# The first two chunks of a two-layer decoder kernel, interleaved by quarter of the memory tokens

## The chip, the cores and the metric

The kernel runs on one core of one Trainium2 chip. The metric is the device time of one execution in microseconds (us); the time before is a median of three runs. A core has a matrix engine (TensorE, PE in the rows; PEld is its weight load), a vector engine (VectorE, DVE), a scalar engine (ScalarE, ACT), GpSimd (POOL) and SyncE (SP), which issues nearly all transfers of this kernel. The engines run programs of their own and meet at semaphores.

## The reference, cut to what matters

Two decoder layers over 256 positions of width 2048. Each layer mixes, then attends to 256 memory tokens with four heads. What the change touches is the very first work of the program, the projection of the normalised memory onto keys and values of layer 0:

```python
def rms_norm(x, g):
    xf = x.astype(jnp.float32)
    y = xf * lax.rsqrt(jnp.mean(xf * xf, axis=-1, keepdims=True) + EPS)
    return (y * g.astype(jnp.float32)).astype(x.dtype)

def cross_attention(h, m, wq, wkv, wo):
    B, S, _ = h.shape
    M = m.shape[1]
    q = (h @ wq).reshape(B, S, XA_HEADS, XA_HEAD_DIM)
    k, v = jnp.split(m @ wkv, 2, axis=-1)
...
        hm = rms_norm(mem, norm_mem_g[l])
        x = x + cross_attention(hx, hm, xa_wq[l], xa_wkv[l], xa_wo[l])
```

## The kernel before, in words

**Chunks and pieces.** Every weight matrix has 2048 rows (16 k tiles of 128) and is worked off in chunks of 256 columns, 136 chunks in all, numbered in the order of the program. Chunks 0 to 7 are the keys of layer 0, 8 to 15 its values. A chunk is cut into NP = 4 pieces, each a quarter of the rows (KP = 4 k tiles, 512 KB of weights). A piece passes through four hands. SP loads it into one of the four slots of `raw` (the slot is the piece's number in its chunk). ACT makes the rounded high part (`split_hi`, into `wpair[..., 0, :]`), DVE the remainder as low part (`split_lo`, into `wpair[..., 1, :]`), and PE multiplies: per k tile two matmuls with 512 columns (high weights against both parts of the activations) and two with 256 (low weights against the high part). The slot of `raw` is free for the next load when DVE has made the low part (`lo_ready`), the slot of `wpair` when PE has done the piece (`piece_done`).

**The operand.** For the first chunks the activations are the memory tokens `xkT`, loaded in four quarters of 512 KB (`load_memory`), scaled by the norm's gain `mem0` (a column of `par`, loaded by ACT's queue) and split into `ypair` the same way: ACT makes the high parts (`features_hi`), DVE the low parts (`features_lo`). The first quarter is shared: DVE makes two of its four high parts.

**The norm.** The factor 1/sqrt(mean of squares) is applied to the results, not to the operand. ACT squares the memory quarter by quarter (`squares`, into `scratch`), DVE adds the quarters up (`add_squares`, L884, then `fold_squares`, L889 and L892, into `acc`), and PE sums over partitions with a matmul against ones (`stats`, L286 and L288). DVE and ACT then make the factor (`rs_step`, `rs_root`).

**Banks.** Chunks use two pairs of PSUM banks in turn. PE may start chunk c + 2 when DVE has reduced chunk c out of its banks (`take`, a TENSOR_REDUCE on L861, which increments `evac_done`); DVE multiplies the result by the norm's factor into `xkT` (`keys`, L897).

**Order.** There is no scheduler: each engine's order is the order in which its block is written. In `slot(c, steps)` an engine converts the four pieces of chunk c + 1, and the steps stand at the piece after which they run. ACT takes the four squares in `slot(0)`, one behind each conversion of chunk 1, DVE adds them there in the same way, and PE's `stats` stands in chunk 1 behind its second piece. Ahead of all this PE runs nine matmuls on zeros (L402).

Of the kernel before, what the change touches and what calls it, by code (L numbers as in the profile page):

```python
# [71 lines left out]
def build(nc, x, mem, params, consts, inv_count, pool_w, w_in_even, w_out_even, w_in_odd, w_out_odd,  # L72
          xa_wq, xa_wkv, xa_wo, out, stop=None):
    with ExitStack() as ctx:
# [37 lines left out]
        def view(off, *shape):  # L112
# [45 lines left out]
        evac_done = sem("evac_done")  # L158
        xpair_ready = sem("xpair_ready")
        ypair_ready = sem("ypair_ready")  # L160
        names = """in_sq in_added in_hi first_hi zero_ready tile_done tile_x xt_done eps_ready acc_ready acc_zero stats_done rs_raw rs_root rs_ready mem_keys
            lb_a lb_b lb_c lb_d lb_ready prod_ready cs_ready diff_ready diff_scaled mixed_ready pool_g pool_sig_ready pool_gs pool_mm pool_y
            y_hi hg_logit hg_sig hg_f0 hg_f1 hg_logf hg_bcum hg_exps hg_d hg_kexp hg_keys hg_ktr hg_kcopy hg_values
            hg_u hg_state hg_query hg_scores hg_scores_m hg_omm hg_osq hg_otr hg_r0 hg_r1 hg_gate hg_gsig hg_gg0 hg_gg1 hg_y0 hg_y1
# [17 lines left out]
        @block.sync  # L182
        def _(sp):
            def load_chunk(c, w, col):
                for p in range(NP):
                    sp.wait_ge(lo_ready, c * 4 + (p + 1))
                    sp.dma_start(raw[:, p], w[:, KP * p:KP * (p + 1), bass.ds(col, CH)]).then_inc(raw_in[p], 16)

            def plain(c0, w, n_chunks, first=0):
                with sp.Fori(first, n_chunks // 2, 1) as it:  # L190
                    for j in range(2):
                        load_chunk(it * 2 + (c0 + j), w, it * (2 * CH) + j * CH)

            def wide(c0, w):
                for e in range(4):
                    for half in range(2):
                        for p in range(NP):
                            c, k = c0 + 8 + 2 * e + half, 8 * half + 2 * p
                            sp.wait_ge(lo_ready, c * 4 + (p + 1))
                            sp.dma_start(raw[:, p].rearrange("p (a b) n -> p a (b n)", a=2),  # L200
                                         w[:, k:k + 2, D + e * 2 * CH:D + (e + 1) * 2 * CH]).then_inc(raw_in[p], 16)

            def load_memory(p):
                sp.dma_start(xkT[:, KP * p:KP * (p + 1), :], mem[:, KP * p:KP * (p + 1), :]).then_inc(mem_in[p], 16)

            def load_piece(c, p, w, col):
                sp.wait_ge(lo_ready, c * 4 + (p + 1))
                sp.dma_start(raw[:, p], w[:, KP * p:KP * (p + 1), col:col + CH]).then_inc(raw_in[p], 16)

            for p in range(NP):  # L210
                load_memory(p)
                load_piece(0, p, W_kv[0], 0)
            for p in range(NP):
                load_piece(1, p, W_kv[0], 1 * CH)
                if p == 1:
                    sp.dma_start(cst[:], consts).then_inc(const_in, 16)
            for p in range(NP):
                load_piece(2, p, W_kv[0], 2 * CH)
                sp.dma_start(xT[:, KP * p:KP * (p + 1), :], x[:, KP * p:KP * (p + 1), :]).then_inc(x_in, 16)
            for p in range(NP):  # L220
                load_piece(3, p, W_kv[0], 3 * CH)
            plain(C_KV0, W_kv[0], 8, first=2)
            wide(C_KV0, W_kv[0])
            sp.wait_ge(s["acc_ready"], 2)
            sp.dma_start(pool_inv, inv_count).then_inc(pool_in, 16)
            sp.dma_start(pool_wt, pool_w[0].rearrange("g (t p) d -> p (g t) d", p=P)).then_inc(pool_in, 16)
            plain(C_POOL, W_ine, 8)
            with sp.Fori(0, 4, 1) as it:
                for j, base in enumerate((3, 4, 2, 5)):
# [24 lines left out]
        def _(pe):  # L254
# [37 lines left out]
            def kv(c0, first=0, ready=None):  # L292
                with pe.Fori(first, 4, 1) as it:
                    for j in range(2):
                        chunk(it * 2 + (c0 + j), j, ypair, "T", ready if j == 0 else None)
                for e in range(4):
                    for half in range(2):
                        for p in range(NP):
                            wide_piece(c0 + 8 + 2 * e + half, e, half, p)
# [100 lines left out]
            pe.wait_ge(s["zero_ready"], 1)  # L400
            for n in range(9):
                mm(ps[:, 7, 0:S], sq[:, 0, 0:P], sq[:, 1, :], start=True, stop=True, skip_group_check=True)  # L402
            chunk(0, 0, ypair, "T", (ypair_ready, 0))
            chunk(1, 1, ypair, "T", hooks=((1, lambda: (
                pe.wait_ge(const_in, 16),
                stats(1, columns=True))),))
            kv(C_KV0, first=1)

            for c in range(C_POOL, C_GATE):
                if c == C_POOL:  # L410
# [162 lines left out]
        def _(act):  # L573
# [20 lines left out]
                fn(in_sq[:, p, :], src[:, KP * p:KP * (p + 1), :].rearrange("p k n -> p (k n)"),  # L594
                   ACT.Square).then_inc(s["in_sq"], 1)

            def features_hi(dst, src, gain, p, n=KP):
                for k in range(KP * p, KP * p + n):
                    last = fn(dst[:, k, 0, :], src[:, k, :], ACT.Copy, scale=prm(gain, k, 1))
                last.then_inc(s["in_hi"], 1)  # L600

            def out_stage(c0, heads=None, pair=True, steps=(), after=None):
                def hi(it, j):
# [59 lines left out]
            act.wait_ge(s["eps_ready"], 1)  # L663
            fn(xa_sum[:, 0:1], eps, ACT.Copy)
            act.wait_ge(par_in, 16)
            for p in range(NP):
                act.wait_ge(mem_in[p], 16)
                features_hi(ypair, xkT, "mem0", p, KP // 2 if p == 0 else KP)
                split_hi(0, p)

            slot(0, tuple((p, lambda p=p: squares(xkT, p)) for p in range(NP)))

            def bounds():
                act.wait_ge(s["lb_a"], 2)
# [160 lines left out]
        def _(dve):  # L835
# [36 lines left out]
                dve.wait_ge(s["rs_ready"], n)  # L872

            def features_lo(dst, src, gain, p, hi0, done):
                dve.wait_ge(s["in_hi"], hi0 + p + 1)
                for k in range(KP * p, KP * (p + 1)):
                    last = v.scalar_tensor_tensor(dst[:, k, 1, :], src[:, k, :], prm(gain, k, 1),
                                                  dst[:, k, 0, :].bitcast(F32), ALU.mult, ALU.subtract)
                last.then_inc(done, 2)
# [141 lines left out]
            for k in range(KP // 2, KP):
                last = v.tensor_scalar(ypair[:, k, 0, :], xkT[:, k, :], prm("mem0", k, 1), None, ALU.mult)
            last.then_inc(s["first_hi"], 1)
            dve.wait_ge(s["first_hi"], 1)
            for k in (2, 3, 0, 1):
                if k == 0:
                    dve.wait_ge(s["in_hi"], 1)
                last = v.scalar_tensor_tensor(ypair[:, k, 1, :], xkT[:, k, :], prm("mem0", k, 1),
                                              ypair[:, k, 0, :].bitcast(F32), ALU.mult, ALU.subtract)
            last.then_inc(ypair_ready, 2)  # L1030
# [387 lines left out]
```

## Time and profile before

| | |
|---|---|
| median of three runs (lowest, highest) | 1649.04 us (1648.74, 1649.05) |
| span of the profiled execution, first to last instruction | 1647.2 us |
| difference between that median and that span | 1.84 us |
| PE busy in the span | 1633.7 us (99%) |
| DVE, ACT, POOL busy | 70%, 48%, 11% |
| moved from and to memory | 180 GB/s over the span |

The profile comes from an execution of its own. Its span runs from the first to the last instruction; the time of a run is 1.84 us longer than that, which lies ahead of the first and behind the last instruction. The changed program differs from this one in the first 60 us or so alone.

### The profile page before, as it was taken

How to read it: one execution, taken by the hardware profiler on the slowest of the kernel's cores; microseconds unless marked ns; L12 is line 12 of the kernel's file. 1: busy time of each engine (PE TensorE's matmuls, PEld its weight loads, DVE VectorE, ACT ScalarE, POOL GpSimd, SP SyncE). 2: the span in 40 equal slices, each digit the busy share in tenths (PEclk: the TensorE clock that was granted, in tenths of full speed). 3: DMA queues.
4: the chain of work that ended last, by engine and by line, in shares of the span. 5: the costliest groups of instructions: out<-in, count | busy, mean ns of one | idle time of the engine just before them, and what ended most of it. 6: DMA issues, size and time to landing. Idle time of an engine off the chain costs nothing.

```text
span 1647.2 us, 25993 instructions
## 1 busy us (share of the span) xinstructions
PE 1633.7 (99%) x9492; PEld 1424.3 (86%) x9492; DVE 1154.7 (70%) x1269; ACT 796.1 (48%) x939; POOL 183.8 (11%) x126
## 2 busy tenths in 40 slices
PE   8999999999999999999999999999999999999998
PEld 7888888888888888988888888888888888888887
DVE  8855597777776777767765557767667777677664
ACT  6633434465554455445433345555555554455433
POOL 0000060000004310043100000000000003400043
PEclk9999999999999999999999999999999999999999
DMA  9666755555556554457666665556555556555363
GB/s 311 200 192 192 230 179 167 179 169 163 166 166 190 185 173 142 149 171 232 189 186 196 193 182 175 168 165 189 158 186 182 175 174 187 179 171 158 116 204 115
DMA packets 274680, 296.58 MB, mean 180 GB/s; under 512 B 9024, under 2 KB 255936, under 8 KB 274624
## 3 DMA queue, kind: packets, MB, share of 16 engines
q1 hardware_dynamic: 274480, 295.73, 58.3%
q8 instruction: 38, 0.62, 0.2%
q14 instruction: 18, 0.15, 0.0%
q10 hardware_dynamic: 144, 0.07, 0.0%
HBM read 293.68 MB, written 2.10 MB: 180 GB/s over the span
## 4 chain that ended last, share of the span: by engine, by line
PE 96%; DVE 2%; DMA 1%; ACT 1%; issue 1%; DVEq 0%; SPq 0%; ACTq 0%
PE ps L266 53%; PE ps L269 26%; PE ps L309 11%; PE ps L383 1%; PE ps L364 1%; DMA raw<-xa_wkv 1%; DVE wpair L842 1%; PE ps L509 0%; PE ps L524 0%; PE ps L423 0%; PE ps L516 0%; PE ps L374 0%; PE ps L446 0%; PE ps L478 0%; PE ps L473 0%
## 5 line engine op out<-in xcount | busy, mean ns | idle before, releaser
L842 DVE TENSOR_TENSOR wpair<-raw,wpair 128x1024 fp32r<-128x1024 f32 x544 | 700.8, 1301 | 306.0 <-ACT wpair L579 303.2
L579 ACT ACTIVATE wpair<-raw 128x1024 fp32r<-128x1024 f32 x544 | 574.5, 1059 | 698.1 <-PE ps L269 583.2
L266 PE MATMUL ps<-xpair,wpair 128*128 128x512 f32 x1920 | 607.6, 398 | 1.0 <-DVE xv L910 1.0
L266 PE MATMUL ps<-ypair,wpair 128*128 128x512 f32 x1528 | 481.1, 396 | 2.9 <-DVE wpair L842 2.9
L269 PEld LDWEIGHTS ps<-xpair,wpair 128*128 128x128 f32 x1920 | 361.0, 188 | 84.8
L269 PE MATMUL ps<-xpair,wpair 128*128 128x256 f32 x1920 | 378.1, 278 | 0.0
L269 PEld LDWEIGHTS ps<-ypair,wpair 128*128 128x128 f32 x1528 | 287.3, 188 | 67.5
L269 PE MATMUL ps<-ypair,wpair 128*128 128x256 f32 x1528 | 300.6, 278 | 0.0
L266 PEld LDWEIGHTS ps<-xpair,wpair 128*128 128x128 f32 x1920 | 293.1, 189 | 2.9 <-issue 2.0
L266 PEld LDWEIGHTS ps<-ypair,wpair 128*128 128x128 f32 x1528 | 232.6, 189 | 3.9 <-issue 3.2
L309 PE MATMUL ps<-wpair,ypair 128*128 128x512 f32 x768 | 174.5, 389 | 0.0
L309 PEld LDWEIGHTS ps<-wpair,ypair 128*128 128x128 f32 x768 | 144.1, 188 | 29.8
L1324 POOL TENSOR_TENSOR scratch<-xT,par 128x512 f32 (+1 forms) x24 | 42.3, 1764 | 825.1 <-DVE xT L996 825.1
L861 DVE TENSOR_REDUCE tmp<-ps 128x512 f32<-128x1024 f32 x88 | 107.5, 1222 | 31.2 <-PE ps L269 31.0
L266 PE MATMUL ps<-wpair,xpair 128*128 128x512 f32 x384 | 122.4, 400 | 0.0
L269 PEld LDWEIGHTS ps<-wpair,xpair 128*128 128x128 f32 x384 | 72.2, 188 | 17.0
L269 PE MATMUL ps<-wpair,xpair 128*128 128x256 f32 x384 | 75.6, 278 | 0.0
L266 PEld LDWEIGHTS ps<-wpair,xpair 128*128 128x128 f32 x384 | 59.1, 189 | 0.4
L1310 POOL TENSOR_TENSOR acc<-acc,sq 128x512 f32<-128x512 f32 x31 | 54.7, 1764 | 2.4
L1000 DVE TENSOR_TENSOR xpair<-scratch,xpair 128x512 f32 (+1 forms) x24 | 17.9, 745 | 42.3 <-ACT xpair L607 42.3
L607 ACT ACTIVATE xpair<-scratch 128x512 f32 (+1 forms) x24 | 15.2, 633 | 66.1 <-POOL scratch L1324 66.1
L994 DVE TENSOR_TENSOR xT<-ps,xT 128x512 f32 (+1 forms) x31 | 21.4, 690 | 24.7 <-PE ps L269 24.7
(186 smaller groups left out, 908.2 us busy)
## 6 DMA issues: line engine op xcount, KB each, us to landing
raw<-xa_wkv SPq DMA_DIRECT2D x128, 512.0 KB, 4.5
raw<-w_in_odd SPq DMA_DIRECT2D x128, 512.0 KB, 3.9
raw<-w_in_even SPq DMA_DIRECT2D x96, 512.0 KB, 3.7
raw<-xa_wq SPq DMA_DIRECT2D x64, 512.0 KB, 3.5
raw<-xa_wo SPq DMA_DIRECT2D x64, 512.0 KB, 3.6
raw<-w_out_even SPq DMA_DIRECT2D x32, 512.0 KB, 4.1
raw<-w_out_odd SPq DMA_DIRECT2D x32, 512.0 KB, 4.2
xkT<-mem SPq DMA_DIRECT2D x8, 512.0 KB, 6.8
```

Of the source, the lines that this page charges most:

```text
L266: mm(ps[:, 2 * parity + j, :], still[:, k, 0, j * P:(j + 1) * P], move[:, k].rearrange("p h n -> p (h n)"), start=(k == 0), stop=False)
L269: last = mm(ps[:, 2 * parity + j, S:2 * S], still[:, k, 1, j * P:(j + 1) * P], move[:, k, 0], start=False, stop=(k == KT - 1))
L309: last = mm(ps[:, 2 * (e % 2) + r, :].rearrange("p (b n) -> p b n", b=2), ypair[:, k, x_part, r * P:(r + 1) * P], wpair[:, KP * p + 2 * a: ...
L364: last = mm(ps[:, 4, r * S:(r + 1) * S], xq_qp[:, k, q_part, r * P:(r + 1) * P], ypair[:, bass.ds(h * 4 + k, 1), k_part, :].rearrange("p a ...
L383: last = mm(ps[:, 6 + b // 2, (b % 2) * S:(b % 2 + 1) * S], xq_v[:, m, v_part, b * P:(b + 1) * P], xq_pt[:, m, p_part, :], start=(m == 0 a ...
L579: fn(wpair[:, KP * p:KP * (p + 1), 0, :], raw[:, p], ACT.Copy).then_inc(hi_ready, 1)
L842: v.tensor_tensor(wpair[:, kp, 1, :], raw[:, p], wpair[:, kp, 0, :].bitcast(F32), ALU.subtract).then_inc(lo_ready, 1)
L861: v.tensor_reduce(dst, ps[:, 2 * parity:2 * parity + 2, :].rearrange("p j (h n) -> p j n h", h=2), AX.X, ALU.add).then_inc(evac_done, 1)
L994: v.tensor_tensor(xT[:, blk, :], both[:, :, 0], xT[:, blk, :], ALU.add).then_inc(s["x_half"], 1)
L1000: v.tensor_tensor(xpair[:, bass.ds(it * 4 + 2 * j, 2), 1, :], out_xg, xpair[:, bass.ds(it * 4 + 2 * j, 2), 0, :].bitcast(F32), ALU.subtrac ...
L1310: ins = g.tensor_tensor(acc[:], acc[:], sq[:], ALU.add)
L1324: g.tensor_tensor(dst, xT[:, blk, :], gb, ALU.mult).then_inc(s["xg_ready"], 1)
```

## The change

PE no longer does chunk 0 and then chunk 1. It does a piece of chunk 0 and the same piece of chunk 1 for each quarter of the memory: eight pieces i = 2q + j, for quarter q and chunk j. SP's loads, ACT's and DVE's conversions follow that order. The first quarter and the first piece of weights come in two halves each, with semaphores of their own, and PE may start on the first half. The memory's squares stand behind the conversions on ACT, the sums on DVE stand behind the low part of the first piece of chunk 2, and PE takes `stats` in chunk 2 behind its second piece. DVE reduces chunk 0 (`first_take(0)`) behind the low part of the second piece of chunk 2, and chunk 1 behind that of the third; the multiplication by the norm's factor follows in `slot(2)`.

```diff
@@ SP
-            for p in range(NP):
-                load_memory(p)
-                load_piece(0, p, W_kv[0], 0)
-            for p in range(NP):
-                load_piece(1, p, W_kv[0], 1 * CH)
-                if p == 1:
-                    sp.dma_start(cst[:], consts).then_inc(const_in, 16)
+            def load_first(i):
+                q, j = i // 2, i % 2
+                sp.wait_ge(lo_ready, i + 1)
+                sp.dma_start(raw[:, i % NP], W_kv[0][:, KP * q:KP * (q + 1), j * CH:(j + 1) * CH]).then_inc(raw_in[i % NP], 16)
+
+            for k, mem_sem, raw_sem in ((0, s["mem_half"], s["raw_half"]), (KP // 2, mem_in[0], raw_in[0])):
+                sp.dma_start(xkT[:, k:k + KP // 2, :], mem[:, k:k + KP // 2, :]).then_inc(mem_sem, 16)
+                sp.dma_start(raw[:, 0, k:k + KP // 2, :], W_kv[0][:, k:k + KP // 2, 0:CH]).then_inc(raw_sem, 16)
+            load_first(1)
+            for q in range(1, NP):
+                load_memory(q)
+                load_first(2 * q)
+                load_first(2 * q + 1)
+            sp.dma_start(cst[:], consts).then_inc(const_in, 16)
@@ PE
-            chunk(0, 0, ypair, "T", (ypair_ready, 0))
-            chunk(1, 1, ypair, "T", hooks=((1, lambda: (
+            for i in range(2 * NP):
+                q, j, w = i // 2, i % 2, KP * (i % NP)
+                if i == 0:
+                    pe.wait_ge(s["lo_half"], 1)
+                    pe.wait_ge(ypair_ready, 1)
+                for kk in range(KP):
+                    k = KP * q + kk
+                    if kk == (KP // 2 if i == 0 else 0):
+                        pe.wait_ge(lo_ready, i + 5)
+                        pe.wait_ge(ypair_ready, 2 * (q + 1))
...
+                last.then_inc(piece_done, 1)
+            chunk(2, 0, ypair, "T", hooks=((1, lambda: (
                 pe.wait_ge(const_in, 16),
                 stats(1, columns=True))),))
-            kv(C_KV0, first=1)
+            chunk(3, 1, ypair, "T")
+            kv(C_KV0, first=2)
@@ ACT
-            for p in range(NP):
-                act.wait_ge(mem_in[p], 16)
-                features_hi(ypair, xkT, "mem0", p, KP // 2 if p == 0 else KP)
-                split_hi(0, p)
-
-            slot(0, tuple((p, lambda p=p: squares(xkT, p)) for p in range(NP)))
+            for k, mem_sem, raw_sem in ((0, s["mem_half"], s["raw_half"]), (KP // 2, mem_in[0], raw_in[0])):
+                act.wait_ge(mem_sem, 16)
+                fn(ypair[:, k, 0, :], xkT[:, k, :], ACT.Copy, scale=prm("mem0", k, 1)).then_inc(s["in_hi"], 1)
+                act.wait_ge(raw_sem, 16)
+                half = fn(wpair[:, k:k + KP // 2, 0, :], raw[:, 0, k:k + KP // 2, :], ACT.Copy)
+                half.then_inc(hi_ready if k else s["hi_half"], 1)
+            split_hi(0, 1)
+            for q in range(1, NP):
+                act.wait_ge(mem_in[q], 16)
+                features_hi(ypair, xkT, "mem0", q)
+                split_hi(q // 2, 2 * q % NP)
+                split_hi(q // 2, 2 * q % NP + 1)
+                squares(xkT, q - 1)
+            squares(xkT, NP - 1)
...
-            slot(1, ((0, lambda: rs_root(1, mrs)),))
-            slot(2)
+            slot(1)
+            slot(2, ((1, lambda: rs_root(1, mrs)),))
@@ DVE
-            dve.wait_ge(mem_in[0], 16)
...
-            split_lo(0, 0)
-            for p in range(1, NP):
-                features_lo(ypair, xkT, "mem0", p, 0, ypair_ready)
-                split_lo(0, p)
+            for n, (k, mem_sem) in enumerate(((0, s["mem_half"]), (KP // 2, mem_in[0]))):
+                dve.wait_ge(mem_sem, 16)
+                v.tensor_scalar(ypair[:, k + 1, 0, :], xkT[:, k + 1, :], prm("mem0", k + 1, 1), None,
+                                ALU.mult).then_inc(s["first_hi"], 1)
...
+                half.then_inc(lo_ready if n else s["lo_half"], 1)
+            split_lo(0, 1)
+            for q in range(1, NP):
+                features_lo(ypair, xkT, "mem0", q, 0, ypair_ready)
+                split_lo(q // 2, 2 * q % NP)
+                split_lo(q // 2, 2 * q % NP + 1)
...
-            slot(0, sums(0))
-            slot(1, ((0, lambda: rs_step(1, mrs)), (0, keys(0, 0, 0)), (END, keys(0, 0, 1))))
-            slot(2, ((END, keys(0, 1, 0)),))
+            def first_take(j):
+                dve.wait_ge(piece_done, 11 + j)
+                v.tensor_reduce(tmp[:, j], ps[:, 2 * j:2 * j + 2, :].rearrange("p j (h n) -> p j n h", h=2),
+                                AX.X, ALU.add).then_inc(evac_done, 1)
+
+            def first_keys(j):
+                v.tensor_tensor(xkT[:, 2 * j:2 * j + 2, :], tmp[:, j], mrs_row2, ALU.mult).then_inc(s["mem_keys"], 1)
+
+            split_lo(2, 0)
+            for _, work in sums(0):
+                work()
+            split_lo(2, 1)
+            first_take(0)
+            split_lo(2, 2)
+            first_take(1)
+            split_lo(2, 3)
+            dve.wait_ge(evac_done, 4)
+            slot(2, ((1, lambda: rs_step(1, mrs)), (1, lambda: first_keys(0)), (2, lambda: first_keys(1)),
+                     (END, lambda: dve.wait_ge(s["mem_keys"], 2)), (END, keys(0, 1, 0))))
```

On the vector engine, behind the last quarter's low parts, the kernel before has this order (`wpair<-raw` is a low part of weights, `scratch` holds the squares, the last row reduces chunk 0):

```order
L842 TENSOR_TENSOR wpair<-raw,wpair 128x4x256 [waits hi_ready] x3
L884 TENSOR_TENSOR scratch<-scratch 128x1024 [waits in_sq]
L842 TENSOR_TENSOR wpair<-raw,wpair 128x4x256 [waits hi_ready,in_added]
L884 TENSOR_TENSOR scratch<-scratch 128x1024 [waits in_sq]
L842 TENSOR_TENSOR wpair<-raw,wpair 128x4x256 [waits hi_ready,in_added]
L884 TENSOR_TENSOR scratch<-scratch 128x1024 [waits in_sq]
L889 TENSOR_TENSOR scratch<-scratch 128x512 [waits in_added]
L892 TENSOR_TENSOR acc<-scratch 128x256 [waits in_added]
L842 TENSOR_TENSOR wpair<-raw,wpair 128x4x256 [waits hi_ready]
L869 TENSOR_SCALAR mrs<-ps 128x258 [waits stats_done]
L871 RECIPROCAL mrs<-mrs 128x258 [waits rs_root]
L861 TENSOR_REDUCE tmp<-ps 128x512 [waits piece_done,rs_ready]
```

In the changed kernel the same place reads so, from the low parts of pieces i = 6 and 7 and of chunk 2's first piece (the three of the first row) to the reduction of chunk 0 and of chunk 1:

```order
L875 TENSOR_TENSOR wpair<-raw,wpair 128x4x256 [waits hi_ready] x3
L918 TENSOR_TENSOR scratch<-scratch 128x1024 [waits in_sq]
L918 TENSOR_TENSOR scratch<-scratch 128x1024 [waits in_sq,in_added] x2
L923 TENSOR_TENSOR scratch<-scratch 128x512 [waits in_added]
L926 TENSOR_TENSOR acc<-scratch 128x256 [waits in_added]
L875 TENSOR_TENSOR wpair<-raw,wpair 128x4x256 [waits hi_ready]
L1082 TENSOR_REDUCE tmp<-ps 128x512 [waits piece_done]
L875 TENSOR_TENSOR wpair<-raw,wpair 128x4x256 [waits hi_ready]
L1082 TENSOR_REDUCE tmp<-ps 128x512 [waits piece_done]
```

The three additions no longer alternate with low parts; they and the two folds stand in one run between the first and the second low part of chunk 2, and the reduction of chunk 0 stands two rows behind them and no longer waits for the norm's factor.

On the scalar engine the kernel before reads so from the last quarter of the memory on, up to the second of four squares (`scratch<-xkT` is a square, `ypair<-xkT` a high part of the memory, `wpair<-raw` one of weights):

```order
L599 ACTIVATE ypair<-xkT,par 128x256 [waits mem_in3]
L599 ACTIVATE ypair<-xkT,par 128x256 x3
L579 ACTIVATE wpair<-raw 128x4x256 [waits piece_done,raw_in3]
L579 ACTIVATE wpair<-raw 128x4x256 [waits piece_done,raw_in0]
L594 ACTIVATE scratch<-xkT 128x1024
L579 ACTIVATE wpair<-raw 128x4x256 [waits piece_done,raw_in1]
L594 ACTIVATE scratch<-xkT 128x1024
```

In the changed kernel, from the last quarter on:

```order
L623 ACTIVATE ypair<-xkT,par 128x256 [waits mem_in3]
L623 ACTIVATE ypair<-xkT,par 128x256 x3
L603 ACTIVATE wpair<-raw 128x4x256 [waits piece_done,raw_in2]
L603 ACTIVATE wpair<-raw 128x4x256 [waits piece_done,raw_in3]
L618 ACTIVATE scratch<-xkT 128x1024 x2
L603 ACTIVATE wpair<-raw 128x4x256 [waits piece_done,raw_in0]
L603 ACTIVATE wpair<-raw 128x4x256 [waits piece_done,raw_in1]
```

Two conversions now stand behind each quarter, and the last two squares stand together ahead of the conversion of chunk 2's first piece, the last but one row.

## Rows read from the trace of the kernel before

**Rows 1.** Who waited for whom on PE: us in total, times, longest.
```profile
PE ps L266 <- DVE wpair L842: 2.9, 3, 1.4
```

**Rows 2.** PE in order of time: start us, us, what, idle before and its releaser.
```profile
1.49 6.29 PE L402 MATMUL ps<-sq 128*128 128x256 f32 x18 [1.49 <-DVE sq L1016]
9.22 0.70 PE L266 MATMUL ps<-ypair,wpair 128*128 128x512 f32 x2 [1.45 <-DVE wpair L842]
10.00 0.63 PE L266 MATMUL ps<-ypair,wpair 128*128 128x512 f32 x2
...
12.70 0.74 PE L266 MATMUL ps<-ypair,wpair 128*128 128x512 f32 x2 [0.45 <-DVE wpair L842]
...
26.51 0.40 PE L269 MATMUL ps<-ypair,wpair 128*128 128x256 f32 x2
28.16 0.67 PE L286 MATMUL ps<-acc,cst 128*128 128x256 f32 x2 [1.26 <-DVE acc L892]
...
29.03 0.70 PE L266 MATMUL ps<-ypair,wpair 128*128 128x512 f32 x2
...
34.69 0.63 PE L266 MATMUL ps<-ypair,wpair 128*128 128x512 f32 x2
```

**Rows 3.** ACT in order of time, same columns.
```profile
5.54 0.91 ACT L599 ACTIVATE ypair<-xkT,par 128x256 fp32r<-128x256 f32 x2 [2.85 <-DMA par<-params]
6.81 1.06 ACT L579 ACTIVATE wpair<-raw 128x1024 fp32r<-128x1024 f32 x1 [0.36 <-DMA raw<-xa_wkv]
8.09 1.71 ACT L599 ACTIVATE ypair<-xkT,par 128x256 fp32r<-128x256 f32 x4 [0.23 <-DMA xkT<-mem]
9.71 1.05 ACT L579 ACTIVATE wpair<-raw 128x1024 fp32r<-128x1024 f32 x1
...
16.68 1.06 ACT L579 ACTIVATE wpair<-raw 128x1024 fp32r<-128x1024 f32 x1 [0.35 <-DMA raw<-xa_wkv]
17.64 1.04 ACT L594 ACTIVATE scratch<-xkT 128x1024 f32<-128x1024 f32 x1
18.59 1.04 ACT L579 ACTIVATE wpair<-raw 128x1024 fp32r<-128x1024 f32 x1
...
25.76 1.06 ACT L579 ACTIVATE wpair<-raw 128x1024 fp32r<-128x1024 f32 x1 [0.94 <-DMA raw<-xa_wkv]
```

**Rows 4.** DVE in order of time, same columns.
```profile
6.19 1.67 DVE L1028 SCALAR_TENSOR_TENSOR ypair<-xkT,par,ypair 128x256 fp32r<-128x256 f32 x4
7.90 1.23 DVE L842 TENSOR_TENSOR wpair<-raw,wpair 128x1024 fp32r<-128x1024 f32 x1
...
19.67 1.23 DVE L842 TENSOR_TENSOR wpair<-raw,wpair 128x1024 fp32r<-128x1024 f32 x1 [0.31 <-ACT wpair L579]
20.81 1.22 DVE L884 TENSOR_TENSOR scratch<-scratch 128x1024 f32<-128x1024 f32 x1
22.07 1.23 DVE L842 TENSOR_TENSOR wpair<-raw,wpair 128x1024 fp32r<-128x1024 f32 x1
...
26.87 0.69 DVE L889 TENSOR_TENSOR scratch<-scratch 128x512 f32<-128x512 f32 x1
27.59 0.42 DVE L892 TENSOR_TENSOR acc<-scratch 128x256 f32<-128x256 f32 x1
27.93 1.22 DVE L842 TENSOR_TENSOR wpair<-raw,wpair 128x1024 fp32r<-128x1024 f32 x1
...
31.93 1.22 DVE L861 TENSOR_REDUCE tmp<-ps 128x512 f32<-128x1024 f32 x1
```

**Rows 5.** Busy time by stretch: us; PE, PEld, DVE, ACT, POOL; PEclk, DMA share, GB/s.
```profile
1.00:5.80 4.80, 4.31 (x10) 3.50 (x11) 0.70 (x2) 1.75 (x3) 0.00 (x0) 1.00 0.80 225
5.90:7.70 1.80, 1.80 (x9) 1.33 (x7) 1.76 (x5) 1.44 (x3) 0.00 (x0) 1.00 1.04 401
1641.10:1644.10 3.00, 0.00 (x0) 0.00 (x0) 1.05 (x2) 0.74 (x2) 0.00 (x0) 1.00 1.01 403
1644.50:1647.00 2.50, 0.00 (x0) 0.00 (x0) 0.00 (x0) 0.00 (x0) 0.00 (x0) 0.50 0.71 279
46.00:1630.00 1584.00, 1581.33 (x9197) 1.00 0.58 177
```

More of the change, by code:

```diff
@@ L160, in build @@
         ypair_ready = sem("ypair_ready")
-        names = """in_sq in_added in_hi first_hi zero_ready tile_done tile_x xt_done eps_ready acc_ready acc_zero stats_done rs_raw rs_root rs_ready mem_keys
+        names = """mem_half raw_half hi_half lo_half in_sq in_added in_hi first_hi zero_ready tile_done tile_x xt_done eps_ready acc_ready acc_zero stats_done rs_raw rs_root rs_ready mem_keys
             lb_a lb_b lb_c lb_d lb_ready prod_ready cs_ready diff_ready diff_scaled mixed_ready pool_g pool_sig_ready pool_gs pool_mm pool_y
@@ L402, in _ @@
                 mm(ps[:, 7, 0:S], sq[:, 0, 0:P], sq[:, 1, :], start=True, stop=True, skip_group_check=True)
-            chunk(0, 0, ypair, "T", (ypair_ready, 0))
-            chunk(1, 1, ypair, "T", hooks=((1, lambda: (
+            for i in range(2 * NP):
[8 more added lines that the diff above has]
+                        pe.wait_ge(ypair_ready, 2 * (q + 1))
+                    for t in range(2):
+                        mm(ps[:, 2 * j + t, :], wpair[:, w + kk, 0, t * P:(t + 1) * P],
+                           ypair[:, k].rearrange("p h n -> p (h n)"), start=(k == 0), stop=False)
+                    for t in range(2):
+                        last = mm(ps[:, 2 * j + t, S:2 * S], wpair[:, w + kk, 1, t * P:(t + 1) * P], ypair[:, k, 0],
+                                  start=False, stop=(k == KT - 1))
+                last.then_inc(piece_done, 1)
+            chunk(2, 0, ypair, "T", hooks=((1, lambda: (
                 pe.wait_ge(const_in, 16),
                 stats(1, columns=True))),))
-            kv(C_KV0, first=1)
+            chunk(3, 1, ypair, "T")
+            kv(C_KV0, first=2)
             for c in range(C_POOL, C_GATE):
@@ L595, in squares, with features_hi @@
                    ACT.Square).then_inc(s["in_sq"], 1)
-            def features_hi(dst, src, gain, p, n=KP):
-                for k in range(KP * p, KP * p + n):
+            def features_hi(dst, src, gain, p):
+                for k in range(KP * p, KP * p + KP):
                     last = fn(dst[:, k, 0, :], src[:, k, :], ACT.Copy, scale=prm(gain, k, 1))
-                last.then_inc(s["in_hi"], 1)
+                    if k % 2:
+                        last.then_inc(s["in_hi"], 1)
             def out_stage(c0, heads=None, pair=True, steps=(), after=None):
@@ L874, in features_lo @@
             def features_lo(dst, src, gain, p, hi0, done):
-                dve.wait_ge(s["in_hi"], hi0 + p + 1)
                 for k in range(KP * p, KP * (p + 1)):
+                    if k % 2 == 0:
+                        dve.wait_ge(s["in_hi"], 2 * hi0 + k // 2 + 1)
                     last = v.scalar_tensor_tensor(dst[:, k, 1, :], src[:, k, :], prm(gain, k, 1),
@@ L1019, in _ @@
             dve.wait_ge(par_in, 16)
-            dve.wait_ge(mem_in[0], 16)
[L1021 to L1030, printed above, removed]
-            split_lo(0, 0)
-            for p in range(1, NP):
-                features_lo(ypair, xkT, "mem0", p, 0, ypair_ready)
-                split_lo(0, p)
+            for n, (k, mem_sem) in enumerate(((0, s["mem_half"]), (KP // 2, mem_in[0]))):
+                dve.wait_ge(mem_sem, 16)
+                v.tensor_scalar(ypair[:, k + 1, 0, :], xkT[:, k + 1, :], prm("mem0", k + 1, 1), None,
+                                ALU.mult).then_inc(s["first_hi"], 1)
+                dve.wait_ge(s["in_hi"], n + 1)
+                dve.wait_ge(s["first_hi"], n + 1)
+                for m in (k, k + 1):
+                    last = v.scalar_tensor_tensor(ypair[:, m, 1, :], xkT[:, m, :], prm("mem0", m, 1),
+                                                  ypair[:, m, 0, :].bitcast(F32), ALU.mult, ALU.subtract)
+                last.then_inc(ypair_ready, 1)
+                dve.wait_ge(hi_ready if n else s["hi_half"], 1)
+                half = v.tensor_tensor(wpair[:, k:k + KP // 2, 1, :], raw[:, 0, k:k + KP // 2, :],
+                                       wpair[:, k:k + KP // 2, 0, :].bitcast(F32), ALU.subtract)
+                half.then_inc(lo_ready if n else s["lo_half"], 1)
[4 more added lines that the diff above has]
+                split_lo(q // 2, 2 * q % NP + 1)
             def x_lo(p):
```

## The prediction

> **What bounds the kernel now.** The busy share says PE, and the views by stretch say where there is anything left to win. From 46 to 1630 us PE is busy 1581.33 of 1584 us [rows 5]: the change does not touch that part and nothing can be had there. The view of waits [rows 1] names one wait of size, for a low part of weights, 2.9 us in three waits. PE in order of time [rows 2] shows what the beginning costs. Nine matmuls on zeros run to 1.49 + 6.29 = 7.78. The first real one starts at 9.22, 1.45 late. At 12.70 it waits 0.45 for the second piece. At 26.51 + 0.40 = 26.91 it reaches the sums for the norm, which it gets at 28.16. The next real matmul starts at 29.03, so `stats` costs 29.03 - 28.16 = 0.87 of PE's time, wait aside. Chunk 2 starts at 34.69. That last number is what everything is set against: behind it both kernels have the same work for PE, except that in the changed one `stats` is still to come.
>
> PE's own pace: eight k tiles from 29.03 to 34.69, the first 10.00 - 9.22 = 0.78 after a stop, the others (34.69 - 29.03 - 0.78) / 7 = 0.70. A piece is four, 2.79.
>
> Then ACT [rows 3] for the pace of transfers and conversions. Its waits for transfers date them. By 6.81 the first two blocks of 512 KB are there (memory and weights); the load that ends its wait at 16.68 is the ninth block. So a block takes (16.68 - 6.81) / 7 = 1.41 us, the two sizes of row mixed. Steps on ACT, from start to start: four high parts of the memory 9.71 - 8.09 = 1.62, a conversion 17.64 - 16.68 = 0.96, a square 18.59 - 17.64 = 0.95.
>
> Last DVE [rows 4]: a low part and what follows it 20.81 - 19.67 = 1.14; an addition, whose follower waits for its end, 22.07 - 20.81 = 1.26; the first fold 27.59 - 26.87 = 0.72, the second 27.93 - 27.59 = 0.34; a reduction 1.22. From the low part's end at 7.90 + 1.23 = 9.13 to PE's start at 9.22 is 0.09.
>
> **The start.** The halves can bring PE's first matmul forward only to 7.78, because the nine on zeros stand ahead of it in PE's order. Are they ready by then? The gain's column `par` landed at 5.54 [rows 3]. The halves do not delay it; I leave it there. One high part on ACT, then two low parts on DVE at about 0.4 each (1.67 for four [rows 4]) end near 7.0. A half low part is not in the trace; the nearest row of 512 columns is the fold, 0.69 [rows 4], and a whole one is 1.23. With 0.7 it ends near 7.75, with 1.23 at 8.2. I take 7.8 for PE's start. The second half ends near 9.6, PE stops 0.4 after its first two k tiles and ends piece 0 at about 11.05. Pieces 1 to 7 then follow without a stop if the converters keep ahead (worked out next): 11.05 + 7 x 2.79 = 30.6 for the end of chunk 1.
>
> **The chain that decides: transfers, ACT, DVE.** The blocks in the new order: halves to 6.8 (the same 1 MB), then weights 1, memory 1, weights 2, weights 3, memory 2, weights 4 and 5, memory 3, weights 6 and 7, constants, chunk 2's first piece. At 1.41 each: memory 1 at 9.6, weights 3 at 12.45, memory 3 at 18.1, weights 7 at 20.9, chunk 2's first piece, the fourteenth block, at 6.8 + 12 x 1.41 = 23.7. ACT is gated by weights 3 at 12.45 and has no pause afterwards: five conversions (3 to 7), four squares, two groups of high parts, 5 x 0.96 + 4 x 0.95 + 2 x 1.62 = 11.84. That is 24.3; each load it meets was there before and each slot of `wpair` free (PE ends piece 3 at 19.4, and ACT comes to conversion 7 at 21.4). Then the conversion of chunk 2's first piece, 1.06, to 25.35.
>
> PE has its low parts in time: DVE makes that of piece 7 by 23.7, and PE needs it at 27.8. But before PE may start chunk 2, DVE has to reduce chunk 0, and in DVE's order that stands behind a long row: low part 1.14, three additions 3 x 1.26 = 3.78, folds 0.72 + 0.34, low part 1.14, reduction 1.22. Sum 8.34. From 25.4 this ends at 33.74, and PE starts chunk 2 at 33.83, having been done since 30.6. The wait that left the middle of chunk 1 thus comes back, longer, at the door of chunk 2.
>
> **What the trace leaves open** is when chunk 2's first piece lands. In the kernel before it is the fourteenth block as well, due at 16.68 + 5 x 1.41 = 23.73, and ACT gets it at 25.76 [rows 3], 2.0 late. I cannot tell from these rows whether that delay comes with the place in the program. So two ends: no delay, and 33.83; or 25.76, then ACT 1.06, DVE 0.05 later, 8.34 and 0.09, and PE starts at 35.30. I take 34.7, nearer to the row.
>
> **The sum.** Chunk 2 starts at 34.7 instead of 34.69. `stats` has still to be done, 0.87, and the first k tile after a stop costs 0.78 instead of 0.70, so + 0.96. Ends: 33.83 gives + 0.1, 35.30 gives + 1.6. Behind that the load is light again. Both remaining low parts of chunk 2, with chunk 1's reduction, end about 3.6 after 34.7, and PE needs the third piece at 34.7 + 2 x 2.79 + 0.87. The factor is made in chunk 3's shadow. In the profile's terms 1647.2 + 0.96 = 1648.2; set against the median, 1649.04 + 0.96 = **1650.0 us**. What can be told from no change is about 0.2% (3.3 us) here. The forecast is no change that a measurement can tell.
>
> **The rivals.**
>
> *The clock falls (slower).* PE stands still for 34.7 - 30.6 = 4.1 us, longer than anywhere in the trace of before between its first and last matmul. Rows show that standing still can cost it: the granted clock is 1.00 for 3 us after the last matmul and 0.50 later, the lower of the two levels, 1.2 GHz [rows 5]. At the program's head PE also works at half pace first, 4.31 us for ten matmuls up to 5.8 against nine in 1.80 after it. A start at the lower level costs half of the 4.4 us from 1.49 to about 5.9, 2.2 us. That gives 1650.0 + 2.2 = 1652.2; it is slower by more than 0.2% if the low level lasts beyond 2 x (3.3 - 0.96) = 4.7 us. Against it: the clock still read 1.00 in the 3 us behind the last matmul, and by its lower bound this stop is hardly longer, 3.2. The Trainium skill (TensorE: Matmul & The Clock Gate, on HAM oscillation) warns of the same, that long pauses between bursts of matmuls put the array back to half rate; by that rule the time would be the 1652.2 above, and the rows of the span's end agree that a pause of a few us is enough.
>
> *PE does not wait (the change's full worth).* If DVE reduced chunk 0 as soon as it is done, chunk 2 would start at 30.6: 30.6 + 0.95 - 34.69 = - 3.1, so 1645.9, faster by 0.19%. For it: nothing in PE's own order forbids this, and every matmul of pieces 0 to 7 has its operands in time. Against it: the low part ahead of DVE's row of 8.34 would have to start at 22.2, and its weights are not there before 23.7. Only if the transfers ran 1.5 us ahead of the pace of before would it come about.
>
> *The earlier start is all that shows.* If PE stalled at neither the second half nor later, the start would bring 9.22 - 7.8 = 1.4 us and the end 1647.6. It cannot add up with the chain above, where PE's arrival at 30.6 plays no part: start PE 1 us earlier, and it waits 1 us longer. I count it with the case before.
>
> *Transfers are slower than before.* The four halves are four more completions in a busy queue, and memory rows of half the length. If that costs 0.1 us for each of the first eight blocks, chunk 2 starts 0.8 later: 1650.8. It stays within 0.2%.
>
> **How the numbers follow.** The forecast with its ends has 0.70, and its own range is 1648.9 to 1651.0. The fallen clock has 0.17, at 1651.3 to 1653.8; half of that is slower by over 0.2%. No wait has 0.07, at 1645.5 to 1647.6, a third of it faster by over 0.2%. Slower transfers have 0.06, at 1650.5 to 1652. A range of 1648.2 to 1653.0 leaves out most of the no-wait case and the end of the clock's, about 0.15 in all. Faster 0.03, within 0.2% 0.86, slower 0.11.
>
> **What would show it.** PE's first real matmul should start at 7.8 instead of 9.22, with a stop of about half a us two k tiles later and none at pieces 1 to 7. The wait for `acc` in rows 2 should be gone, and a new one stand at chunk 2, 3.2 to 4.7 us, ended by DVE's reduction of chunk 0 at 33.8 to 35.3. DVE's row of additions and folds should begin about 26.5. The granted clock should be 1.00 behind that stop. I am wrong if PE's wait there is under 1 us, if the clock reads less than 1.00 there, or if a stop shows in chunks 3 to 6.

## The result and the profile after

The changed kernel takes 1651.40 us in the median of 19 runs (1648.93 to 1652.38), the kernel before 1649.03 in as many (1648.74 to 1649.19). The ratio is 1.0013, 95% interval 1.0007 to 1.0019: 2.4 us slower, less than the 0.2% of the forecast and inside its range, but not at its likeliest value. The changed kernel's runs lie 3.5 us apart, those of the kernel before 0.5.

PE in order of time in the changed kernel, from its head and from the end of chunk 1 on (start us, us, what, idle before and its releaser; L421 and L424 are the interleaved pieces, L273 and L276 chunk 2, L293 `stats`):

```profile
1.50 6.99 PE L409 MATMUL ps<-sq 128*128 128x256 f32 x18 [1.50 <-DVE sq L1050]
8.14 0.81 PE L421 MATMUL ps<-ypair,wpair 128*128 128x512 f32 x2
8.79 0.40 PE L424 MATMUL ps<-ypair,wpair 128*128 128x256 f32 x2
9.03 0.62 PE L421 MATMUL ps<-ypair,wpair 128*128 128x512 f32 x2
...
30.49 0.39 PE L424 MATMUL ps<-ypair,wpair 128*128 128x256 f32 x2
34.96 1.22 PE L273 MATMUL ps<-ypair,wpair 128*128 128x512 f32 x2 [4.08 <-DVE tmp L1082]
...
36.41 1.05 PE L273 MATMUL ps<-ypair,wpair 128*128 128x512 f32 x2
...
37.69 0.77 PE L273 MATMUL ps<-ypair,wpair 128*128 128x512 f32 x2
...
38.53 0.63 PE L273 MATMUL ps<-ypair,wpair 128*128 128x512 f32 x2
...
42.02 0.59 PE L293 MATMUL ps<-acc,cst 128*128 128x256 f32 x2
...
42.81 0.72 PE L273 MATMUL ps<-ypair,wpair 128*128 128x512 f32 x2
```

Against [rows 2]: the first real matmul is at 8.14 instead of 9.22, the stops at the second piece and ahead of `stats` are gone, and one of 4.08 us stands at chunk 2, ended by DVE's reduction L1082. The next three k tiles start 1.45, 1.28 and 0.84 us apart instead of 0.70. The view by stretch shows why (columns as in [rows 5]): PE still, then at the lower level, then at the upper one.

```profile
30.90:34.20 3.30, 0.00 (x0) 0.00 (x0) 3.23 (x5) 1.40 (x2) 0.00 (x0) 1.00 0.96 340
35.00:37.50 2.50, 2.50 (x8) 2.12 (x9) 2.50 (x3) 0.00 (x0) 0.00 (x0) 0.50 0.73 231
38.50:42.00 3.50, 3.50 (x22) 3.06 (x21) 1.23 (x1) 1.06 (x1) 0.00 (x0) 1.00 0.70 212
```

What DVE did meanwhile, in order of time: a low part that starts late for want of ACT's high part, then the row of additions and folds, the second low part, and only then the reduction for which PE waits. ACT's rows name what was late for it: the weights of chunk 2's first piece, 0.79 at 25.48.

```profile
26.57 1.23 DVE L875 TENSOR_TENSOR wpair<-raw,wpair 128x1024 fp32r<-128x1024 f32 x1 [2.33 <-ACT wpair L603]
27.71 3.73 DVE L918 TENSOR_TENSOR scratch<-scratch 128x1024 f32<-128x1024 f32 x3
31.48 0.69 DVE L923 TENSOR_TENSOR scratch<-scratch 128x512 f32<-128x512 f32 x1
32.21 0.42 DVE L926 TENSOR_TENSOR acc<-scratch 128x256 f32<-128x256 f32 x1
32.55 1.22 DVE L875 TENSOR_TENSOR wpair<-raw,wpair 128x1024 fp32r<-128x1024 f32 x1
33.69 1.22 DVE L1082 TENSOR_REDUCE tmp<-ps 128x512 f32<-128x1024 f32 x1
```

```profile
4.54 0.51 ACT L693 ACTIVATE ypair<-xkT,par 128x256 fp32r<-128x256 f32 x1 [1.86 <-DMA par<-params]
...
9.91 1.71 ACT L623 ACTIVATE ypair<-xkT,par 128x256 fp32r<-128x256 f32 x4 [0.35 <-DMA xkT<-mem]
...
12.84 1.06 ACT L603 ACTIVATE wpair<-raw 128x1024 fp32r<-128x1024 f32 x1 [0.27 <-DMA raw<-xa_wkv]
...
22.70 1.99 ACT L618 ACTIVATE scratch<-xkT 128x1024 f32<-128x1024 f32 x2
25.48 1.06 ACT L603 ACTIVATE wpair<-raw 128x1024 fp32r<-128x1024 f32 x1 [0.79 <-DMA raw<-xa_wkv]
```

The account, set against 34.69 in the kernel before: chunk 2 starts at 34.96, 0.27 later. `stats` is still to do, 42.81 - 42.02 = 0.79. Chunk 2's first eight k tiles take 42.02 - 34.96 = 7.06, where eight behind a stop at the upper clock took 34.69 - 29.03 = 5.66 in the kernel before [rows 2]: 1.40 of slow clock. With 0.08 for the slower first tile behind a stop (0.78 instead of 0.70) the sum is 0.27 + 0.79 + 1.40 + 0.08 = 2.54; the spans differ by 1649.6 - 1647.2 = 2.4.

### The profile page after: what moved, and what is told of

Read it like the earlier page. It is cut to its first block, busy times and chain, and to the rows that moved or that the text cites. A ratio compares the mean times of both kernels' runs of the same rounds, so it can differ in the third digit from the quotient of the medians.

```text
span 1649.6 us, 25993 instructions
## 1 busy us (share of the span) xinstructions
PE 1635.4 (99%) x9492; PEld 1425.1 (86%) x9492; DVE 1154.8 (70%) x1270; ACT 796.3 (48%) x940; POOL 183.8 (11%) x126
## 4 chain that ended last, share of the span: by engine, by line
PE 95%; DVE 2%; DMA 1%; ACT 1%; issue 1%; SPq 0%; DVEq 0%; ACTq 0%
PE ps L273 52%; PE ps L276 26%; PE ps L316 11%; PE ps L390 1%; PE ps L371 1%; DMA raw<-xa_wkv 1%; DVE wpair L875 1%; PE ps L533 0%; PE ps L548 0%; PE ps L447 0%; PE ps L540 0%; PE ps L381 0%; PE ps L470 0%; ACT wpair L603 0%; PE ps L502 0%
## 5 line engine op out<-in xcount | busy, mean ns | idle before, releaser
L273 PE MATMUL ps<-xpair,wpair 128*128 128x512 f32 x1920 | 607.3, 398 | 1.0 <-DVE xv L944 1.0
L273 PE MATMUL ps<-ypair,wpair 128*128 128x512 f32 x1464 | 461.7, 397 | 5.0 <-DVE tmp L1082 4.1
L276 PEld LDWEIGHTS ps<-xpair,wpair 128*128 128x128 f32 x1920 | 360.7, 188 | 85.2
L276 PE MATMUL ps<-xpair,wpair 128*128 128x256 f32 x1920 | 377.8, 278 | 0.0
L276 PEld LDWEIGHTS ps<-ypair,wpair 128*128 128x128 f32 x1464 | 275.6, 188 | 65.2
L273 PEld LDWEIGHTS ps<-xpair,wpair 128*128 128x128 f32 x1920 | 293.1, 189 | 2.9 <-issue 2.0
L276 PE MATMUL ps<-ypair,wpair 128*128 128x256 f32 x1464 | 288.2, 278 | 0.0
L273 PEld LDWEIGHTS ps<-ypair,wpair 128*128 128x128 f32 x1464 | 223.6, 189 | 5.5 <-DVE tmp L1082 4.3
L273 PE MATMUL ps<-wpair,xpair 128*128 128x512 f32 x384 | 122.3, 400 | 0.0
L276 PEld LDWEIGHTS ps<-wpair,xpair 128*128 128x128 f32 x384 | 72.1, 188 | 17.1
L276 PE MATMUL ps<-wpair,xpair 128*128 128x256 f32 x384 | 75.6, 278 | 0.0
L273 PEld LDWEIGHTS ps<-wpair,xpair 128*128 128x128 f32 x384 | 59.1, 189 | 0.4
L1028 DVE TENSOR_TENSOR xT<-ps,xT 128x512 f32 (+1 forms) x31 | 21.4, 690 | 24.7 <-PE ps L276 24.7
```

Source lines behind the costliest of these rows:

```text
L273: mm(ps[:, 2 * parity + j, :], still[:, k, 0, j * P:(j + 1) * P], move[:, k].rearrange("p h n -> p (h n)"), start=(k == 0), stop=False)
L276: last = mm(ps[:, 2 * parity + j, S:2 * S], still[:, k, 1, j * P:(j + 1) * P], move[:, k, 0], start=False, stop=(k == KT - 1))
L1028: v.tensor_tensor(xT[:, blk, :], both[:, :, 0], xT[:, blk, :], ALU.add).then_inc(s["x_half"], 1)
```

## The experiments

Theory A: chunk 2's start hangs on DVE's row between the landing of chunk 2's weights and the reduction of chunk 0; PE's arrival plays no part while that door is shut, and the lower clock behind the stop is a cost of its own. Rivals: the fallen clock costs nothing (B), PE's own work sets the time (C), the landing alone decides (D), the earlier start shows at the end (E). Differences below are medians against runs of the kernel before on the same chip (1648.91 for e1 to e4, 1649.29 for e5 to e7, 1648.95 for e8 to e10).

**e1, zeros in the stop.**

```diff
+            for n in range(8):
+                mm(ps[:, 7, 0:S], sq[:, 0, 0:P], sq[:, 1, :], start=True, stop=True, skip_group_check=True)
             chunk(2, 0, ypair, "T", hooks=((1, lambda: (
```

> The changed kernel with eight of the matmuls on zeros (3.5 us at the upper clock) put between chunk 1 and chunk 2, where PE stands still for 4.1 us. Theory A (the wait is set by DVE's row ahead of the reduction, and the lower clock behind it is a cost of its own): chunk 2 still starts at about 35.0, the granted clock stays 1.00, the 1.4 us of slow k tiles go: 1650.2, with the runs within 1 us of each other. Rival B (the clock's fall costs nothing of its own, or falls anyway): 1651.4 as the changed kernel. Rival C (the wait is PE's own and more work there pushes it out): 1653 or more.

Measured: 1649.82, + 0.9 (ratio 1.0005, 0.9996 to 1.0014), all runs within 1.4 us. PE in order of time and the stretch of chunk 2's beginning:

```profile
31.28 3.62 PE L428 MATMUL ps<-sq 128*128 128x256 f32 x16
34.78 0.73 PE L273 MATMUL ps<-ypair,wpair 128*128 128x512 f32 x2
...
40.46 0.60 PE L293 MATMUL ps<-acc,cst 128*128 128x256 f32 x2
34.50:42.00 7.50, 7.50 (x44) 6.37 (x43) 5.04 (x6) 2.56 (x4) 0.00 (x0) 1.00 0.74 225
```

Chunk 2 starts as late as before, the clock reads 1.00, and its eight k tiles take 40.46 - 34.78 = 5.68 instead of 7.06. More work on PE made the kernel 1.5 us faster (+ 0.9 instead of + 2.4); all eleven runs lie below the slowest 15 of the changed kernel's 19. That is the price of the clock; B and C fall.

**e2, the sums ahead of the low part.**

```diff
-            split_lo(2, 0)
             for _, work in sums(0):
                 work()
+            split_lo(2, 0)
             split_lo(2, 1)
             first_take(0)
```

> The changed kernel with DVE's three additions and two folds moved ahead of the low part of chunk 2's first piece, into the 2.3 us in which DVE waits for that piece. Theory A (DVE's row between that low part and the reduction is what PE waits for): the additions run from 24.7 to 29.0, the two low parts and the reduction end at 32.5, PE stops 1.7 us instead of 4.1, the clock stays 1.00: about 1647.9. Rival D (the landing of chunk 2's weights alone decides, and the row behind it would have fitted): no change, 1651.4.

Measured: 1648.02, - 0.9 (0.9994, 0.9985 to 1.0003). Its profiled execution, the slowest of its eleven runs:

```profile
28.76 2.35 DVE L875 TENSOR_TENSOR wpair<-raw,wpair 128x1024 fp32r<-128x1024 f32 x2
31.03 1.21 DVE L1082 TENSOR_REDUCE tmp<-ps 128x512 f32<-128x1024 f32 x1
32.30 0.72 PE L273 MATMUL ps<-ypair,wpair 128*128 128x512 f32 x2 [1.80 <-DVE tmp L1082]
32.30:33.20 0.90, 0.90 (x5) 0.82 (x6) 0.90 (x1) 0.00 (x0) 0.00 (x0) 1.00 1.05 360
33.20:36.60 3.40, 3.40 (x13) 2.87 (x12) 2.56 (x3) 1.06 (x1) 0.00 (x0) 0.53 1.05 339
```

The same instructions in another order, and PE starts 2.66 us sooner: D falls. What A did not foresee is the clock. It reads 1.00 when PE goes on after only 1.80 us and for 0.9 us more, and then falls to the lower level (0.53 is the mean of a stretch that still holds a little of the upper one).

**e3, the constants behind chunk 2's first piece.**

```diff
-            sp.dma_start(cst[:], consts).then_inc(const_in, 16)
             for p in range(NP):
                 load_piece(2, p, W_kv[0], 2 * CH)
+                if p == 0:
+                    sp.dma_start(cst[:], consts).then_inc(const_in, 16)
```

> The changed kernel with the constants' transfer (512 KB) issued behind chunk 2's first piece instead of ahead of it. If that piece is late because of what stands ahead of it in the queue, it lands 1.3 us earlier, about 24.2, DVE's row and PE's start of chunk 2 move with it to about 33.7, the stop is 2.8 us and the clock mostly stays: 1649.0. If it is late because of something at that time (a stretch from 22 to 25 us in which less is delivered), it still lands near 25.5: 1651.4 or a little under.

Measured: 1650.54, + 1.6 (1.0009, 1.0000 to 1.0018), between the two. ACT converts that piece at 24.73 straight behind its squares, without a wait, and PE starts chunk 2 at 34.20 instead of 34.96. So in the changed kernel the weights cost 0.8 us over what ACT's own row allows, and the constants ahead of them in the queue made them late by at least that much.

**e4, the first quarter whole.** Halves undone on SP, PE, ACT and DVE, as in the kernel before; the interleaving stays.

> The changed kernel with the first quarter and the first piece of weights whole again, as in the kernel before: PE starts near 9.2 instead of 8.1. Theory A (PE's arrival at chunk 2 plays no part): PE arrives 0.5 to 1 us later and waits that much less; the shorter stop lets the clock stay more often, so 1650.2 to 1651.4, not slower than the changed kernel. Rival E (the earlier start is a gain that shows): 1652.4, slower than the changed kernel by 1.

Measured: 1651.26, + 2.35 (1.0014, 1.0005 to 1.0023), the changed kernel's + 2.37. PE stops 2.93 us instead of 4.08 and starts chunk 2 at 34.85. The earlier start shows nowhere, as A says; E falls here. That the shorter stop would spare the clock did not come true.

**e5, the reduction first.**

```diff
-            split_lo(2, 0)
-            for _, work in sums(0):
-                work()
-            split_lo(2, 1)
-            first_take(0)
-            split_lo(2, 2)
-            first_take(1)
-            split_lo(2, 3)
+            add1, add2, add3, fold = (work for _, work in sums(0))
+            add1()
+            add2()
+            split_lo(2, 0)
+            first_take(0)
+            split_lo(2, 1)
+            add3()
+            first_take(1)
+            fold()
+            split_lo(2, 2)
+            split_lo(2, 3)
```

> The changed kernel with DVE's order at the door of chunk 2 rewritten: two additions ahead of the first low part of chunk 2, then that low part, the reduction of chunk 0, the second low part, the third addition, the reduction of chunk 1, the folds, the other low parts. Theory A: the reduction of chunk 0 ends by 29.4, before PE is through with chunk 1 at 30.9, so PE does not stop, the clock stays 1.00, and the full worth shows: 30.9 + 0.87 - 34.69 = - 2.9, about 1646.1. Rival F (another wait takes over at once, a low part of chunk 2 or the sums for stats): a stop of 1 us or more in chunk 2 and 1647.5 or more.

Measured: 1645.84, - 3.45 (0.9980, 0.9971 to 0.9989), 0.8 us between its fastest and slowest run. DVE and PE at the door, and the stretch behind it:

```profile
24.11 2.48 DVE L918 TENSOR_TENSOR scratch<-scratch 128x1024 f32<-128x1024 f32 x2
26.62 1.22 DVE L875 TENSOR_TENSOR wpair<-raw,wpair 128x1024 fp32r<-128x1024 f32 x1
27.98 1.23 DVE L1082 TENSOR_REDUCE tmp<-ps 128x512 f32<-128x1024 f32 x1
...
30.33 0.40 PE L424 MATMUL ps<-ypair,wpair 128*128 128x256 f32 x2
30.56 0.63 PE L273 MATMUL ps<-ypair,wpair 128*128 128x512 f32 x2
28.00:46.00 18.00, 18.00 (x106) 15.75 (x105) 15.90 (x16) 9.40 (x10) 0.00 (x0) 1.00 0.82 273
```

The reduction ends at 29.21, PE passes from chunk 1 to chunk 2 at 30.56 without a stop, and F, another wait in its place, does not appear. This version beats both kernels.

**e6 and e8, the halves alone, in the kernel before.** e6 starts PE on the first half as the changed kernel does and leaves everything else; e8 adds seven matmuls on zeros behind the first piece.

> The kernel before with the halves of the first quarter and of the first piece alone: PE starts near 8.1 instead of 9.22. Theory A (PE then waits for what it waited for before: the second piece, and the sums for the norm at 28.0, which hang on transfers, ACT and DVE): no change, 1648.6 to 1649.2. Rival E (an earlier start shows at the end): 1.1 us less, 1647.8.

> The kernel before with the halves alone, and seven matmuls on zeros (3.0 us) between its first and its second piece, where PE stopped for 3.25 us. If the halves alone were slower because the longer stop let the clock fall: the clock stays 1.00, the second piece still starts at about 14.0, the sums for the norm come at about 28 as in the kernel before, and the time is that of before, within 0.4 us. If they were slower because the second quarter of the memory lands 1.3 us later and the whole row of pieces moves with it: 1 us or more above before, as without the zeros.

Measured: e6 1650.56, + 1.3 (1.0008, 0.9999 to 1.0017); e8 1650.18, + 1.2 (1.0007, 0.9998 to 1.0016). Theory A's "no change" is missed in e6; it is slower, where even rival E expected it faster. e6's profiled execution is the slowest of its eleven runs, and its clock is at the lower level from 13.1 to 19.8 us. ACT in e6, PE there, and that stretch:

```profile
9.40 1.71 ACT L616 ACTIVATE ypair<-xkT,par 128x256 fp32r<-128x256 f32 x4 [1.95 <-DMA xkT<-mem]
14.01 1.22 PE L269 MATMUL ps<-ypair,wpair 128*128 128x512 f32 x2 [3.25 <-DVE wpair L865]
13.10:19.80 6.70, 5.79 (x18) 4.92 (x19) 6.70 (x12) 6.32 (x11) 0.00 (x0) 0.50 1.06 362
```

and ACT in e8, PE at `stats`, and the clock there:

```profile
9.03 1.71 ACT L618 ACTIVATE ypair<-xkT,par 128x256 fp32r<-128x256 f32 x4 [1.87 <-DMA xkT<-mem]
29.00 0.67 PE L289 MATMUL ps<-acc,cst 128*128 128x256 f32 x2 [1.06 <-DVE acc L917]
9.00:29.00 20.00, 18.94 (x106) 16.39 (x105) 17.82 (x25) 18.13 (x25) 0.00 (x0) 1.00 1.01 342
```

The second quarter of the memory lands at 9.40 and 9.03 instead of 8.09 [rows 3], and in e8 the sums for the norm come 0.84 later than 28.16 [rows 2]. With the clock kept up in e8 the loss stays, so the clock is not its main cause in the median. The late quarter fits the 0.84, but no run here halves the blocks without making it late, so that step is argued. The rest, 0.4, lies outside the span (below).

SP's rows say where most of that lateness comes from. Here is the issue of the second quarter, in the kernel before, in e6 and in e8:

```profile
1.68 0.50 SPq L204 DMA_DIRECT2D xkT<-mem  x1
2.68 0.52 SPq L204 DMA_DIRECT2D xkT<-mem  x1
2.67 0.47 SPq L204 DMA_DIRECT2D xkT<-mem  x1
```

Two more issues of about half a us each stand ahead of it, so it starts 1.0 us later; from the start of the issue to ACT's use it is 6.4 us in the kernel before, 6.7 in e6 and 6.4 in e8.

**e7, zeros in e2's stop**, four of them.

> The kernel with the sums ahead of the low part, which still stopped for 1.8 us and still ran some k tiles at the lower clock behind that stop, with four matmuls on zeros (1.7 us) in the stop. Theory A (low clock is a cost of its own that follows even that stop): chunk 2 starts no later than 32.4, the clock stays 1.00 and the slow k tiles go: 1646.7. Rival B (the lower clock there was chance and costs nothing in the median): 1648.0.

Measured: 1647.87, - 1.4 (0.9992, 0.9983 to 1.0001), against e2's - 0.9: half a us better, not the 1.3 expected. The zeros run from 30.99 to 32.88 and chunk 2 starts at 32.83, but DVE's reduction ends only at 31.55 + 1.22 = 32.77, and PE starts chunk 2 0.06 behind that, as in e2 (32.24 and 32.30): it was DVE's row that came half a us later in this execution, and not the zeros that held PE. And e2's runs (1647.20 to 1648.93) suggest that not each paid the full price of the clock. Inconclusive on the size; the clock reads 1.00 from 29 to 40 us.

**e9 and e10, the halves where the door is open.** e9 is e5's order on DVE with e4's whole quarter, e10 is e5 again.

> The kernel with DVE's order rewritten at the door of chunk 2, and the first quarter and piece whole again. Theory A: with that door open PE's arrival decides, so the later start (9.2 instead of 8.1) now costs what PE arrives later, 0.6 to 1.0 us: 2.5 to 2.9 us below before, where the halves gave 3.4. Rival (the halves are worth nothing at any place): the same 3.4 below.

> The kernel with DVE's order rewritten and with the halves, once more, beside the one without them on the same chip: 3.4 us below before, 3.2 to 3.7.

Measured: e9 1646.82, - 2.1 (0.9987, 0.9978 to 0.9996); e10 1645.93, - 3.0 (0.9982, 0.9973 to 0.9991). Both gain less than was expected (2.5 to 2.9 and 3.2 to 3.7), but they differ as expected: now the halves are worth 0.9 us. Chunk 2's start, in e9 and then in e10, shows 0.5 of it:

```profile
31.41 0.63 PE L272 MATMUL ps<-ypair,wpair 128*128 128x512 f32 x2
30.89 0.63 PE L273 MATMUL ps<-ypair,wpair 128*128 128x512 f32 x2
```

The median spans differ by 0.6 (1644.6 and 1644.0), and 0.3 of the 0.9 lies outside the span (below). What gave nothing in e4 shows as soon as PE no longer waits for something else.

## Why the prediction was right in its range and wrong in its likeliest case

**The start.** Predicted 7.8, measured 8.14, and the reason held: the matmuls on zeros stand ahead. They ran 0.7 longer here, and this differs between executions: PE starts at 6.76 in e1 and at 8.26 in e10. ACT's first high part, which waits for `par` and for the memory, came at 4.54, a us sooner than the 5.54 that I left it at; so DVE had the second half at 8.42 and the stop two k tiles in did not come. That us belongs to the halves: in every kernel with halves this work starts between 4.2 and 4.7, in the three with a whole quarter (before, e4, e9) between 5.3 and 5.8. None of this reached the end (e4).

**The chain.** ACT came out of its row at 24.7 for 24.3 predicted: the row began at 12.84 for 12.45 and was as long as summed. Chunk 2's first piece was there at 25.48, between my bounds of 23.7 and 25.76. DVE's row from the low part to the reduction's end took 34.91 - 26.57 = 8.34, as summed. PE was through at 30.88 for 30.6, the stop 4.08 for 4.1, chunk 2 at 34.96 for 34.7. That the piece would land between the bounds was a choice without a reason in the rows, and its hitting so well was luck; e3 now shows that the queue's order carries 0.8 us of the delay. e2 and e5 show that the row is what matters.

**The clock is the step that failed.** The sum charged the stop for its length alone and put nothing for the clock behind it, which was to read 1.00 there; it reads 0.50. The mechanism stood among the rivals, with 2.2 us and a chance of 0.17, and it happened in most runs, as far as a run's mean clock can tell. Three of the 19 have a mean granted clock of 0.999 over the run, and took 1648.93 to 1649.27; the other 16 have 0.997 or 0.998, and took 1650.32 to 1652.38. I argued from one place, the end of the span, where the clock still read 1.00 after 3 us of standing still, and took that for a measure of what PE may stand. e2 shows that 1.80 us can be followed by a fall. The price was over-sized as well, 2.2 against 1.40 in the profile and 1.5 in e1. The range holds the measured 1651.40 because it was drawn wide for this rival; the forecast's own range, 1648.9 to 1651.0, does not. The sum without the fall, 1650.0, is met by e1, 1649.8; the three with 0.999 lie 0.9 below the sum, near its lower bound. None of the three was profiled: they lie 2.3 below the median, which is more than the price of the clock, so something else was earlier in them too, and what it was stays open. The Trainium skill (TensorE: Matmul & The Clock Gate, on HAM oscillation) warns that pauses between bursts of matmuls put the array back to half rate; the rows here agree, 0.50 from 35.0 to 37.5, and the warning deserved more weight than I gave it.

**The other rivals.** "PE does not wait" did not happen in the changed kernel, but its price was right: - 3.1 predicted, - 3.45 and - 3.0 measured in e5 and e10. "Transfers are slower" is borne out by e6 and e8 in the kernel before, and hinted at in the changed one, where the second quarter landed at 9.91 for 9.6. The halves are four transfers in place of two, so two more issues, and not four more, stand ahead of the blocks behind; those two issues make the 1.0 us that the second quarter is issued late in e6 and e8. Whether the smaller rows add to it is not settled; no kernel here separates them from the number of transfers.

## What to carry to other kernels

Before an instruction order is taken over, follow each bank's release: here the reduction that lets PE go on stood behind sums that PE needed only in the middle of chunk 2, and another order of the same eleven instructions on DVE turned 2.4 us of loss into 3.0 to 3.5 us of gain. A start that is made earlier shows only if nothing later holds the same engine, so undo the last wait first and judge the start afterwards (e4 against e9). And a stop of PE is to be priced twice, for its length and for the clock that may fall with it: here 1.4 to 1.5 us on top.

## What the hardware showed that I had not expected

The clock fell in e2 after a stop of 1.80 us, and not before PE had been at work again for 0.9 us. In the kernel before, stops of 1.45 and 1.26 were followed by 1.00 (from 9.2 to 12.0 and from 28.0 to 34.0 us).

Delivery dipped where the first blocks were halved. From 5.5 to 7.5 us e6 got

```profile
5.50:6.50 1.00, 1.00 (x4) 0.86 (x3) 1.00 (x3) 0.66 (x2) 0.00 (x0) 1.00 0.84 228
6.50:7.50 1.00, 1.00 (x6) 0.88 (x5) 0.90 (x3) 0.63 (x1) 0.00 (x0) 1.00 0.62 212
```

GB/s in the last column, and the kernel before

```profile
5.50:6.50 1.00, 1.00 (x5) 0.89 (x4) 0.93 (x3) 0.91 (x2) 0.00 (x0) 1.00 1.11 429
6.50:7.50 1.00, 1.00 (x6) 0.78 (x5) 1.00 (x4) 0.69 (x1) 0.00 (x0) 1.00 0.98 378
```

The time outside the span differs between these kernels: 1.8 us in the kernel before, the changed one, e1, e2, e3 and e7, 1.9 in e5 and e10, 2.0 in e4, 2.2 in e6, e8 and e9. Nothing in the rows tells why. It takes 0.1 from e5's gain and 0.4 from e9's.
